# Moving the scatter of an item's token rows in a mixture-of-experts loop from behind the first gate-up product to between flips and gather

## The chip, the cores and the metric

The kernel runs on one core of a Trainium2 chip. The metric is the device time of one execution in microseconds (us). The core's engines run side by side and are ordered by semaphores: TensorE (PE, with its weight loads shown as PEld), VectorE (DVE), ScalarE (ACT), GpSimd (POOL) and SyncE (SP, which here issues the large transfers). Sixteen DMA engines move the data.

## What is computed

The reference is one layer of a diffusion backbone for 256 latent tokens of width 1024: a modulated RMSNorm, a combined projection into a gated linear attention and a short convolution, an output projection, a second RMSNorm, then a mixture of 32 experts of which each token picks 4, and a final RMSNorm. The part around the change is the mixture of experts:

```python
def expert_block(args):
    tok, e = args
    gu = x_pad[tok] @ w_gu[e] + b_gu[e]
    gate = jnp.minimum(gu[:, 0::2], SWIGLU_LIMIT)
    up = jnp.clip(gu[:, 1::2], -SWIGLU_LIMIT, SWIGLU_LIMIT)
    act = (up + 1.0) * (gate * jax.nn.sigmoid(SWIGLU_ALPHA * gate))
    return act @ w_dn[e] + b_dn[e]
...
y = jnp.zeros((n_tok + 1, d), hn.dtype).at[slot_tok].add(y_slots.reshape(n_slots, d) * slot_w[:, None])
```

## The kernel before, in words

Everything up to the router is done ahead of the expert loop. The loop then works through items: an item is one expert with up to 64 of its tokens. With the inputs used here there are 33 items for 32 experts, so one expert has two items. In the text the first item of that expert is called A and the second B. The order of the work of each engine is written out by hand, and the engines wait for one another by counting semaphores.

**Weights.** An expert's weights are six tiles of 2048 KB: four of the gate-up weights (`ring_gu`, tiles 0 to 3) and two of the down weights (`ring_dn`, the fifth and sixth tile). Each has one slot in SBUF, so there is room for one expert. SP issues the transfers in the loop of lines 442 to 452, tile by tile and in order; each waits until the tile of the expert before it in the same slot has been used by that expert's last item: line 447 for tile 3, line 449 for the sixth tile, line 451 for the others.

**PE's order within an item** (lines 1624 to 1658). Gate-up product of tile 0 (`gate_up(0)`, line 1591), then the scatter of the item before (`scatter(False)`, line 1637; its matmuls are line 1576), gate-up products of tiles 1 and 2, the turn of the picks (lines 1643 to 1649), gate-up product of tile 3, the two flips (`flip`, line 1606, transposes of the gate-up rows), the gather of the next item's tokens (`gather`, line 1567), and the two halves of the down product (`down`, line 1617). A gate-up product shows in the trace as 16 matmul records, the down product's two halves as 32, a scatter as 8 and a gather as 48.

**What the scatter needs.** `put` is the transposed pick matrix of an item: which of the 64 rows goes to which token. PE makes it in a bank of PSUM (the turn), ScalarE copies it out to SBUF (`put` and the weight column `slot_w`, lines 717 and 718). `y_tok` holds the item's down product, weighted; VectorE writes it from the down product's bank (line 1153) when the down product is done and `slot_w` is there. The scatter multiplies `put` and `y_tok` into four PSUM banks that hold the sum over all items. The scatter of the last item (`scatter(True)`, line 1679) stands behind the loop.

**Between flips and down product.** VectorE adds the bias to the flipped rows and clamps them (`clamp`, lines 1157 to 1169), ScalarE takes the sigmoid (line 714), VectorE multiplies (`activate`, lines 1171 to 1180) and so writes `act_st`, for which the down product waits. Each of these is done for two halves.

**ScalarE's order within an item** (lines 716 to 724): the copies of `put` and `slot_w`, the copies of the two halves of the gate-up rows out of PSUM (`rows`), the first sigmoid, the copy of the gathered tokens (`xs_out`), the second sigmoid.

**PSUM.** There are eight banks. The gate-up product uses banks 0 and 1, the down product bank 2, the sum over the items banks 4 to 7. The turned picks use bank 3, as does the first flip; the second flip uses bank 0, the gather bank 1.

Of the kernel before, what the change touches and what calls it, by code (L numbers as in the profile page):

```python
# [18 lines left out]
SEQ = 256  # L19
# [143 lines left out]
def hybrid_layer(nc, x, c, ctx_tok, c_ctx, w_ada, b_ada, norm1_w, w_in, a_up_f, a_bias_f, a_up_b, a_bias_b,  # L163
# [3 lines left out]
    with ExitStack() as stack:  # L167
# [91 lines left out]
        put = at("put", [P, SEQ])  # L259
        slot_w = at("slot_w", [P, 1])  # L260
# [51 lines left out]
        bank = [stack.enter_context(nc.psum_tensor(f"bank{b}", [P, NT], F32)) for b in range(8)]  # L312
        gu_ps = bank[0:2]
        dn_ps = bank[2]
        turn_ps = bank[3]
        acc = bank[4:8]
        gather_ps = gu_ps[1]
        flip_ps = [bank[3], gu_ps[0]]
# [1 line left out]
        def sem(name):  # L320
            return stack.enter_context(nc.semaphore(name))

        def sems(name, n):
# [37 lines left out]
        rows_out, flipped = sem("gu_rows_out"), sem("flipped")  # L361
        biased, gate_c, up_c, sig_done, gated_s, act_ready = (
            sem(n) for n in ("gu_biased", "gate_clamped", "up_clamped", "sigmoid", "gated", "act_ready"))
        scattered, turned, put_ready, slot_w_ready = (
            sem(n) for n in ("scattered", "pick_turned", "put_ready", "slot_w_ready"))
        pick_ready, pickw_ready = sem("pick_ready"), sem("pick_w_ready")
        gathered, xs_ready = sem("gathered"), sem("xs_ready")
        y_s = sem("y_tok_ready")
# [191 lines left out]
        def _(act):  # L560
            def copy(o, i):
                return act.activation(o, i, ACT.Copy)  # L562
# [63 lines left out]
            for t in range(2):  # L626
# [4 lines left out]
                for d in range(2):  # L631
                    last = CH - 1 if d == 0 else 0
# [74 lines left out]
            def item(i, i2, i4):  # L707
                def rows(n):
                    act.wait_ge(gu_full, i4 + 2 * n + 2)
                    copy(gu_rows[:, n, :], gu_ps[n][:, :]).then_inc(rows_out, 1)  # L710

                def sigmoid(n):
                    act.wait_ge(gate_c, i2 + n + 1)
                    act.activation(sig[:, n], gu_c[:, n, 0:2, :], ACT.Sigmoid, scale=ALPHA).then_inc(sig_done, 1)  # L714

                act.wait_ge(turned, i + 1)
                copy(put[:, :], turn_ps[:, 0:SEQ]).then_inc(put_ready, 1)
                copy(slot_w[:, :], turn_ps[:, SEQ:SEQ + 1]).then_inc(slot_w_ready, 1)
                rows(0)
                rows(1)  # L720
                sigmoid(0)
                act.wait_ge(gathered, i + 2)
                xs_out()
                sigmoid(1)

            act.wait_ge(gathered, 1)
            xs_out()
# [3 lines left out]
            with act.Fori(0, GROUPS) as g:  # L731
                with act.If(g * GROUP + 1 < n_items):
                    with act.Fori(0, GROUP) as r:
                        i = act.snap(g * GROUP + r + 1)
# [484 lines left out]
        def _(pe):  # L1219
# [26 lines left out]
            for g in range(4):  # L1246
                pe.wait_ge(diag_done, g + 1)
                for half in range(2):
                    ps = await_bank(pe, f"xT{g}{half}")
                    for k in range(4):  # L1250
                        cols = slice((4 * half + k) * P, (4 * half + k + 1) * P)
                        ins = pe.matmul(ps[:, k * P:(k + 1) * P], (h1, ctx_rows)[g // 2][:, g % 2, cols], diag[:, g, :],  # L1252
                                        start=True, stop=True)
# [85 lines left out]
            for g in range(4):  # L1339
                pe.wait_ge(la_ready, g + 1)  # L1340
                ps = await_bank(pe, f"kp{g}")
                for d in range(2):
                    ins = pe.matmul(ps[:, d * QK:(d + 1) * QK], beyond[:, d, :], la[:, g, d * QK:(d + 1) * QK],
                                    start=True, stop=True)
                filled(ins, f"kp{g}")
            ps = await_bank(pe, "dec")
            for g in (2, 3):
                for dp in range(4):
                    col = 8 * (g - 2) + 2 * dp
                    ins = pe.matmul(ps[:, col:col + 2], la[:, g, dp * P:(dp + 1) * P], in_chunk[:, :],  # L1350
                                    start=True, stop=True)
            filled(ins, "dec")
            for t in range(2):
                ps = await_bank(pe, f"bT{t}")
                for dp in range(4):
                    ins = pe.matmul(ps[:, dp * P:(dp + 1) * P], la[:, t, dp * P:(dp + 1) * P], up_to[:, dp // 2, :],
                                    start=True, stop=True)
# [204 lines left out]
            def gather():  # L1562

                for k in range(KC):
                    for t in range(2):
                        for part in range(3):
                            ins = pe.matmul(gather_ps[:, k * TOK:(k + 1) * TOK], hn2_parts[:, t, part, k // 2 * 2 * P + k % 2:(k // 2 + 1) * 2 * P:2],  # L1567
                                            pick[:, t, 0:TOK], start=(t == 0 and part == 0),
                                            stop=(t == 1 and part == 2))
                ins.then_inc(gathered, 1)  # L1570

            def scatter(last):
                for t in range(2):
                    for h in range(2):
                        rows = slice(h * TOK, (h + 1) * TOK)
                        ins = pe.matmul(acc[2 * t + h][:, :], put[rows, t * P:(t + 1) * P], y_tok[rows, :],  # L1576
                                        start=False, stop=last, skip_group_check=True)
                        if last:
                            ins.then_inc(scattered, 1)

            def item(i, i2, here):
                first = isinstance(i, int)

                def gate_up(j):

                    pe.wait_ge(landed[j], here[j])
                    for n in range(2):
                        for c in range(GU_K):
                            for h in range(2):
                                cols = ring_gu[:, j, c, n * HALF:(n + 1) * HALF]  # L1590
                                ins = pe.matmul(gu_ps[n][h * TOK:(h + 1) * TOK, :], xs[:, GU_K * j + c, :],  # L1591
                                                cols.rearrange("p (a b) -> p a b", b=8)[:, :, 4 * h:4 * h + 4],
                                                start=(j == 0 and c == 0),
                                                stop=(j == GU - 1 and c == GU_K - 1),
                                                skip_group_check=True)
                                if c == GU_K - 1 and j == GU - 1:
                                    ins.then_inc(gu_full, 1)
                                elif c == GU_K - 1 and n == 1:
                                    ins.then_inc(used[j], 1)

                def flip(n):

                    pe.wait_ge(rows_out, i2 + n + 1)
                    for q in range(4):
                        low = q % 2 * 2 + q // 2
                        ins = pe.transpose(flip_ps[n][:, q * P:(q + 1) * P],  # L1606
                                           gu_rows[:, n, low:low + NT - 3:4], ident[:, :])
                    ins.then_inc(flipped, 1)

                def down(n):  # L1610

                    pe.wait_ge(landed[GU + n], here[GU + n])
                    pe.wait_ge(act_ready, i2 + n + 1)
                    for c in range(DN_K):
                        for h in range(2):
                            k = DN_K * n + c
                            ins = pe.matmul(dn_ps[h * TOK:(h + 1) * TOK, :],  # L1617
                                            act_st[:, DN_K * n + c % 2 * 2 + c // 2, :],
                                            ring_dn[:, n, c, h * NT:(h + 1) * NT],
                                            start=(k == 0), stop=(k == KC - 1), skip_group_check=True)  # L1620
                            if c == DN_K - 1:
                                ins.then_inc(dn_full if n else used[GU], 1)

                pe.wait_ge(xs_ready, i + 1)
                gate_up(0)
                if first:
                    table_jobs_1()
                    gate_up(1)
                    table_jobs_2()
                    gate_up(2)  # L1630
                    bias_base()
                    after_read(pe, "items")
                    after_read(pe, "turn")
                else:
                    pe.wait_ge(put_ready, i)
                    pe.wait_ge(y_s, i)
                    scatter(False)
                    gate_up(1)
                    gate_up(2)

                pe.wait_ge(pick_ready, 2 * i + 2)
                pe.wait_ge(pickw_ready, 2 * i + 2)
                for t in range(2):
                    pe.matmul(turn_ps[:, t * P:(t + 1) * P], pick[:, t, :], ident_bf[:, :],
                              start=True, stop=True)
                for t in range(2):
                    ins = pe.matmul(turn_ps[:, SEQ:SEQ + 1], pick_w[:, t, :], ones[:, 0:1],  # L1647
                                    start=(t == 0), stop=(t == 1))
                ins.then_inc(turned, 1)
                gate_up(3)  # L1650
                pe.wait_ge(put_ready, i + 1)
                pe.wait_ge(slot_w_ready, i + 1)
                flip(0)
                flip(1)
                pe.wait_ge(pick_ready, 2 * i + 4)
                gather()
                down(0)
                down(1)

# [9 lines left out]
            with pe.Fori(0, GROUPS) as g:  # L1669
                with pe.If(g * GROUP + 1 < n_items):  # L1670
                    with pe.Fori(0, GROUP) as r:
                        i = pe.snap(g * GROUP + r + 1)
# [35 lines left out]
```

## Time and profile before

| | us |
|---|---|
| median of 3 runs | 1190.75 |
| lowest and highest run | 1190.02 and 1191.06 |
| the profiled execution, its own time | 1188.78 |
| its span in the profile | 1187.0 |
| busy in it: PE | 1098.6 (93%) |
| busy in it: PE weight loads | 505.0 (43%) |
| busy in it: VectorE | 313.2 (26%) |
| busy in it: ScalarE | 159.1 (13%) |
| busy in it: GpSimd | 31.4 (3%) |

The profile is one execution. The span is the time that the trace covers; the execution's own time has a little around it. Busy times are of an engine's own instructions, and PE's are modelled from pipelined matmuls, so a busy PE isn't PE at its peak. Of 452.34 MB that the DMA engines move in all, 447.76 MB go through the queue that SP issues to. A window is a stretch of the span, with each engine's busy time in it, the clock that TensorE was granted (1.00 is full), the busy share of the 16 DMA engines (it can read slightly over 1) and the rate that they moved. The chain of waits goes back from the last instruction, at each step to what released it.

### The profile page before, as it was taken

To read this page: it belongs to the slowest core of one execution; us is meant where nothing else is said; L and a number is where in the kernel's file an instruction comes from. 1 tells how busy PE (TensorE), PEld (TensorE's weight loads), DVE (VectorE), ACT (ScalarE), POOL (GpSimd) and SP (SyncE) were. 2 spreads that over 40 slices of the span, in tenths; PEclk is the share of its full clock that TensorE was granted. 3 is DMA by queue.
4 is the path that set the end of the run, shared out by engine and by line. 5 is a ranking of instruction groups with operands and counts; after the bars stand their busy time and mean duration, and the time that the engine had idled before them with its cause. 6 is when DMAs were issued, how large, how long until landed. Compare 5 with 4: busy or idle time off the path is not lost.

```text
span 1187.0 us, 17618 instructions
## 1 busy us (share of the span) xinstructions
PE 1098.6 (93%) x6785; PEld 505.0 (43%) x6786; DVE 313.2 (26%) x768; ACT 159.1 (13%) x345; POOL 31.4 (3%) x69
## 2 busy tenths in 40 slices
PE   5999999899999999999999999999999999999996
PEld 4545884543343344333333343444333333333332
DVE  2287554621111112111111122111211111111113
ACT  4132101300000001100111011000000000000002
POOL 2310001100000000000000000000000000000000
PEclk9999999899999999999999999999999999999999
DMA  9999381379999999999999969999999999999995
GB/s 352 361 371 363 117 318 31 148 324 427 430 427 430 427 430 427 430 427 430 427 430 427 430 239 415 431 427 430 427 430 427 430 427 430 427 430 427 430 427 209
DMA packets 51363, 452.34 MB, mean 381 GB/s; under 512 B 4072, under 2 KB 4288, under 8 KB 26736
## 3 DMA queue, kind: packets, MB, share of 16 engines
q1 hardware_dynamic: 49600, 447.76, 90.5%
q0 software_dynamic: 1632, 4.28, 1.2%
q8 instruction: 13, 0.21, 0.1%
q10 hardware_dynamic: 112, 0.04, 0.0%
q14 instruction: 6, 0.05, 0.0%
HBM read 451.01 MB, written 1.05 MB: 381 GB/s over the span
## 4 chain that ended last, share of the span: by engine, by line
PE 59%; DMA 33%; DVE 5%; issue 1%; ACT 1%; DVEq 0%; ACTq 0%; SPq 0%
DMA ring_gu<-in_w_gu_dram 32%; PE bank L1591 26%; PE bank L1617 11%; PE bank L1400 4%; PE bank L1226 3%; PE bank L1576 3%; PE bank L1457 2%; DVE gu_b L1161 2%; PE bank L1301 2%; PE bank L1606 1%; DVE gu_c L1168 1%; PE bank L1252 1%; DVE act_st L1178 1%; PE bank L1262 1%; PE bank L1647 1%
## 5 line engine op out<-in xcount | busy, mean ns | idle before, releaser
L1591 PE MATMUL bank<-ring_gu,xs 128*64 128x512 f32 x2112 | 479.6, 598 | 18.8 <-DMA ring_gu<-in_w_gu_dram 18.2
L1591 PEld LDWEIGHTS bank<-ring_gu,xs 128*64 128x64 f32 x2112 | 148.0, 137 | 310.9 <-issue 256.3
L1617 PE MATMUL bank<-ring_dn,act_st 128*64 128x512 f32 x1056 | 233.9, 595 | 40.5 <-DVE act_st L1178 40.5
L1617 PEld LDWEIGHTS bank<-ring_dn,act_st 128*64 128x64 f32 x1056 | 87.4, 137 | 161.9 <-issue 161.9
L1145 DVE TENSOR_SCALAR pick<-slot_no,item_pos 128x128 bf16<-128x128 f32 x66 | 18.7, 284 | 413.6 <-PE bank L1647 413.6
L562 ACT ACTIVATE put<-bank 128x256 f32<-128x256 f32 x33 | 12.7, 383 | 682.7 <-PE bank L1647 682.7
L1153 DVE SCALAR_TENSOR_TENSOR y_tok<-bank,slot_w,g2h 128x512 f32<-128x512 f32 x33 | 24.8, 750 | 213.9 <-PE bank L1617 213.9
L1161 DVE TENSOR_TENSOR gu_b<-bank,bias_e 128x512 f32<-128x512 f32 x66 | 45.4, 688 | 119.3 <-PE bank L1606 119.3
L1576 PE MATMUL bank<-y_tok,put 64*128 64x512 f32 x264 | 65.6, 615 | 0.9 <-DVE y_tok L1153 0.9
L1567 PE MATMUL bank<-pick,hn_parts 128*128 128x64 bf16 x1632 | 53.2, 193 | 0.8 <-DVE pick L1100 0.8
L1567 PEld LDWEIGHTS bank<-pick,hn_parts 128*128 128x128 bf16 x1632 | 52.6, 98 | 1.3 <-DVE pick L1100 0.9
L562 ACT ACTIVATE gu_rows<-bank 128x512 f32<-128x512 f32 x66 | 39.4, 597 | 97.0 <-PE bank L1591 97.0
L1606 PEld LDWEIGHTS bank<-ident,gu_rows 128*128 128x128 f32 x264 | 37.0, 210 | 34.5 <-issue 26.8
L1606 PE MATMUL bank<-ident,gu_rows 128*128 128x128 f32 x264 | 49.5, 310 | 1.4
L1400 PE MATMUL bank<-hnT,ring 128*128 128x256 f32 x192 | 42.8, 381 | 0.2 <-DVE states L913 0.2
L1226 PE MATMUL bank<-ring,hnT 128*128 128x512 f32 x96 | 41.9, 592 | 0.0
L1576 PEld LDWEIGHTS bank<-y_tok,put 64*128 64x128 f32 x264 | 22.8, 186 | 43.2 <-issue 43.2
L1400 PEld LDWEIGHTS bank<-hnT,ring 128*128 128x128 f32 x192 | 36.1, 190 | 6.6 <-issue 2.0
L714 ACT ACTIVATE sig<-gu_c 128x256 f32<-128x256 f32 x66 | 27.2, 413 | 39.5 <-DVE gu_c L1166 39.5
L1178 DVE SCALAR_TENSOR_TENSOR act_st<-gu_c,gated 128x256 f32<-128x256 f32 x66 | 28.0, 425 | 2.2
L1457 PE MATMUL bank<-ring,yT 128*128 128x512 f32 x64 | 28.0, 596 | 0.2 <-ACT yT L562 0.2
L1226 PEld LDWEIGHTS bank<-ring,hnT 128*128 128x128 f32 x96 | 18.3, 190 | 22.9 <-issue 22.9
(277 smaller groups left out, 592.9 us busy)
## 6 DMA issues: line engine op xcount, KB each, us to landing
ring_gu<-in_w_gu_dram SPq DMA_DIRECT2D x128, 2048.0 KB, 22.3
ring_dn<-in_w_dn_dram SPq DMA_DIRECT2D x64, 2048.0 KB, 21.3
ring<-in_w_ada_dram SPq DMA_DIRECT2D x12, 2048.0 KB, 20.6
ring<-in_w_in_dram SPq DMA_DIRECT2D x6, 2048.0 KB, 17.4
ring<-in_w_out_dram SPq DMA_DIRECT2D x2, 2048.0 KB, 12.1
ada_bias<-in_b_ada_dram POOLq DMA_DIRECT2D x8, 256.0 KB, 6.1
h<-in_x_dram SPq DMA_DIRECT2D x2, 512.0 KB, 3.8
ctx_rows<-in_ctx_dram SPq DMA_DIRECT2D x2, 512.0 KB, 7.1
```

The source lines that it names most:

```text
L562: return act.activation(o, i, ACT.Copy)
L714: act.activation(sig[:, n], gu_c[:, n, 0:2, :], ACT.Sigmoid, scale=ALPHA).then_inc(sig_done, 1)
L1161: dve.tensor_tensor(b.rearrange("p q (h t) -> p (q h) t", h=2), flip_ps[n][:, :].rearrange("p (f t) -> p f t", f=8), bias_e[:, 8 * n:8 * n ...
L1178: dve.scalar_tensor_tensor(out=act_st[:, 4 * n:4 * n + 4, :].rearrange("p (f h) t -> p f (h t)", f=2), in0=gu_c[:, n, 2:4, :], scalar=1.0, ...
L1226: ins = pe.matmul(ps, lhs(k), ring[:, head_slot(t), k, cols], start=(k == 0), stop=(k == KC - 1))
L1400: ins = pe.matmul(ps[:, f * SEQ:(f + 1) * SEQ], ring[:, head_slot(t), k, (2 * half + f) * P:(2 * half + f + 1) * P], hnT[:, 0, k, :], star ...
L1457: ins = pe.matmul(ps[:, :], yT[:, k, t * P:(t + 1) * P], ring[:, head_slot(t_out), k, :], start=(k == 4), stop=(k == 3))
L1567: ins = pe.matmul(gather_ps[:, k * TOK:(k + 1) * TOK], hn2_parts[:, t, part, k // 2 * 2 * P + k % 2:(k // 2 + 1) * 2 * P:2], pick[:, t, 0: ...
L1576: ins = pe.matmul(acc[2 * t + h][:, :], put[rows, t * P:(t + 1) * P], y_tok[rows, :], start=False, stop=last, skip_group_check=True)
L1591: ins = pe.matmul(gu_ps[n][h * TOK:(h + 1) * TOK, :], xs[:, GU_K * j + c, :], cols.rearrange("p (a b) -> p a b", b=8)[:, :, 4 * h:4 * h + ...
L1606: ins = pe.transpose(flip_ps[n][:, q * P:(q + 1) * P], gu_rows[:, n, low:low + NT - 3:4], ident[:, :])
L1617: ins = pe.matmul(dn_ps[h * TOK:(h + 1) * TOK, :], act_st[:, DN_K * n + c % 2 * 2 + c // 2, :], ring_dn[:, n, c, h * NT:(h + 1) * NT], sta ...
```

## The change

The scatter of the item before moves from behind the first gate-up product to between the flips and the gather. So that the picks of the item before are still in `put` when it runs there, ScalarE now overwrites `put` later: its two copies move behind the second sigmoid, and a new semaphore, `put_free`, holds them until the scatter has read the old picks. The second sigmoid moves ahead of the copy of the gathered tokens. The turned picks stay in PSUM longer, past the first flip, so they no longer use bank 3, which the flip needs, but bank 2, that of the down product. With that, the wait of PE for the copies moves from ahead of the flips to ahead of the down product, and PE waits for `y_tok` (VectorE has then read the down product's bank) ahead of the turn.

```diff
--- before.py
+++ after.py
@@ -312,7 +312,7 @@
         bank = [stack.enter_context(nc.psum_tensor(f"bank{b}", [P, NT], F32)) for b in range(8)]
         gu_ps = bank[0:2]
         dn_ps = bank[2]
-        turn_ps = bank[3]
+        turn_ps = bank[2]
         acc = bank[4:8]
         gather_ps = gu_ps[1]
         flip_ps = [bank[3], gu_ps[0]]
@@ -361,6 +361,7 @@
         rows_out, flipped = sem("gu_rows_out"), sem("flipped")
         biased, gate_c, up_c, sig_done, gated_s, act_ready = (
             sem(n) for n in ("gu_biased", "gate_clamped", "up_clamped", "sigmoid", "gated", "act_ready"))
+        put_free = sem("put_free")
         scattered, turned, put_ready, slot_w_ready = (
             sem(n) for n in ("scattered", "pick_turned", "put_ready", "slot_w_ready"))
         pick_ready, pickw_ready = sem("pick_ready"), sem("pick_w_ready")
@@ -713,15 +714,17 @@
                     act.wait_ge(gate_c, i2 + n + 1)
                     act.activation(sig[:, n], gu_c[:, n, 0:2, :], ACT.Sigmoid, scale=ALPHA).then_inc(sig_done, 1)
 
-                act.wait_ge(turned, i + 1)
-                copy(put[:, :], turn_ps[:, 0:SEQ]).then_inc(put_ready, 1)
-                copy(slot_w[:, :], turn_ps[:, SEQ:SEQ + 1]).then_inc(slot_w_ready, 1)
                 rows(0)
                 rows(1)
                 sigmoid(0)
+                sigmoid(1)
+                act.wait_ge(turned, i + 1)
+                if not isinstance(i, int):
+                    act.wait_ge(put_free, i)
+                copy(put[:, :], turn_ps[:, 0:SEQ]).then_inc(put_ready, 1)
+                copy(slot_w[:, :], turn_ps[:, SEQ:SEQ + 1]).then_inc(slot_w_ready, 1)
                 act.wait_ge(gathered, i + 2)
                 xs_out()
-                sigmoid(1)
 
             act.wait_ge(gathered, 1)
             xs_out()
@@ -1577,6 +1580,8 @@
                                         start=False, stop=last, skip_group_check=True)
                         if last:
                             ins.then_inc(scattered, 1)
+                if not last:
+                    ins.then_inc(put_free, 1)
 
             def item(i, i2, here):
                 first = isinstance(i, int)
@@ -1632,11 +1637,9 @@
                     after_read(pe, "items")
                     after_read(pe, "turn")
                 else:
-                    pe.wait_ge(put_ready, i)
-                    pe.wait_ge(y_s, i)
-                    scatter(False)
                     gate_up(1)
                     gate_up(2)
+                    pe.wait_ge(y_s, i)
 
                 pe.wait_ge(pick_ready, 2 * i + 2)
                 pe.wait_ge(pickw_ready, 2 * i + 2)
@@ -1648,12 +1651,15 @@
                                     start=(t == 0), stop=(t == 1))
                 ins.then_inc(turned, 1)
                 gate_up(3)
+                flip(0)
+                flip(1)
+                if not first:
+                    pe.wait_ge(put_ready, i)
+                    scatter(False)
+                pe.wait_ge(pick_ready, 2 * i + 4)
+                gather()
                 pe.wait_ge(put_ready, i + 1)
                 pe.wait_ge(slot_w_ready, i + 1)
-                flip(0)
-                flip(1)
-                pe.wait_ge(pick_ready, 2 * i + 4)
-                gather()
                 down(0)
                 down(1)
```

## Rows read from the trace of the kernel before

**Rows 1.** Windows of the expert loop; columns: engines' busy time, granted clock, DMA share, GB/s.

```profile
300.00:470.00 170.00, 162.37 (x1016) 68.21 (x1014) 33.29 (x90) 17.75 (x42) 0.00 (x0) 1.00 1.01 428
730.00:925.00 195.00, 186.10 (x1168) 78.38 (x1166) 38.84 (x105) 20.71 (x49) 0.00 (x0) 1.00 1.01 429
960.00:1140.00 180.00, 164.13 (x1054) 67.09 (x1052) 35.88 (x97) 19.33 (x46) 0.00 (x0) 1.00 1.01 428
```

**Rows 2.** Chain of waits in the expert loop: start us, us, what.

```profile
269.07 1.92 PE bank L1576 x8
...
463.36 1.92 PE bank L1576 x8
...
501.50 3.71 PE bank L1591 x16
505.36 25.46 DMA ring_gu<-in_w_gu_dram
530.86 3.70 PE bank L1591 x16
...
695.96 1.92 PE bank L1576 x8
...
918.00 1.92 PE bank L1576 x8
...
956.67 3.70 PE bank L1591 x16
```

**Rows 3.** Windows around the expert with two items, columns as in group 1.

```profile
685.00:697.00 12.00, 11.56 (x54) 4.67 (x56) 1.80 (x4) 0.14 (x1) 0.00 (x0) 1.00 0.03 11
702.00:705.00 3.00, 3.00 (x17) 0.90 (x13) 0.00 (x0) 0.00 (x0) 0.00 (x0) 1.00 0.97 322
715.00:725.00 10.00, 10.00 (x48) 3.91 (x46) 0.75 (x1) 0.00 (x0) 0.00 (x0) 1.00 0.95 375
```

**Rows 4.** Timeline of SP's queue: start us, us, queue, line, operation, tiles, count.

```profile
243.03 0.88 SPq L418 DMA_DIRECT2D ring_gu<-in_w_gu_dram  x2
...
262.38 0.33 SPq L418 DMA_DIRECT2D ring_dn<-in_w_dn_dram  x1
...
696.13 0.34 SPq L418 DMA_DIRECT2D ring_gu<-in_w_gu_dram  x1
...
701.66 0.33 SPq L418 DMA_DIRECT2D ring_gu<-in_w_gu_dram  x1
...
717.02 0.33 SPq L418 DMA_DIRECT2D ring_dn<-in_w_dn_dram  x1
```

**Rows 5.** Timeline of item A; in brackets idle time before, and its releaser.

```profile
677.09 0.38 ACT L562 ACTIVATE put<-bank 128x256 f32<-128x256 f32 x1 [21.31 <-PE bank L1647]
...
677.37 0.17 ACT L562 ACTIVATE slot_w<-bank 128x1 f32<-128x1 f32 x1
...
677.68 3.65 PE L1591 MATMUL bank<-ring_gu,xs 128*64 128x512 f32 x16 [0.63 <-DMA ring_gu<-in_w_gu_dram]
...
681.26 1.54 PE L1606 MATMUL bank<-ident,gu_rows 128*128 128x128 f32 x8
...
682.52 1.56 PEld L1567 LDWEIGHTS bank<-pick,hn_parts 128*128 128x128 bf16 x48
...
684.00 0.29 DVE L1166 TENSOR_SCALAR gu_c<-gu_b 128x256 f32<-128x256 f32 x1
...
684.74 0.41 ACT L714 ACTIVATE sig<-gu_c 128x256 f32<-128x256 f32 x1
...
685.44 7.09 PE L1617 MATMUL bank<-ring_dn,act_st 128*64 128x512 f32 x32 [1.23 <-DVE act_st L1178]
```

**Rows 6.** Timeline of the last item: its down product.

```profile
1169.99 7.09 PE L1617 MATMUL bank<-ring_dn,act_st 128*64 128x512 f32 x32 [1.23 <-DVE act_st L1178]
```

**Rows 7.** Timeline of the first item: its last gate-up product.

```profile
249.43 5.11 PE L1591 MATMUL bank<-ring_gu,xs 128*64 128x512 f32 x16
```

**Rows 8.** Window inside that product, columns as in group 1.

```profile
250.00:252.00 2.00, 2.00 (x6) 0.47 (x4) 0.63 (x3) 0.00 (x0) 0.00 (x0) 0.50 0.97 418
```

## Prediction, made before the changed kernel ran

> **What bounds the kernel now.** I began with busy times by stretch of the expert loop, because an average over the span mixes two paces. In all three stretches the DMA engines are full: share 1.01, 428 to 429 GB/s, whether PE sets the pace of the items or not [rows 1]. So the loop moves its weights at one rate throughout.
>
> The chain of waits shows the two paces [rows 2]. From the scatter at 269.07 us to the one at 463.36 are 7 periods, (463.36 - 269.07)/7 = 27.76 us each: PE follows PE. From 501.50 to 530.86 an item takes 29.36 us, and the chain passes through a weight transfer of 25.46 us. From 695.96 to 918.00 PE leads again, 8 periods of 27.76 us, and from 956.67 to the end the transfers do. PE can run faster than its weights arrive only because it has a stock of up to one expert (six tiles). It eats 1.6 us of that stock per item, and when it is gone it waits. Six tiles of 2048 KB in 29.36 us are 4.89 us per tile, 428 GB/s.
>
> A shorter item therefore pays only where the stream itself stands still. There is one such place after the start of the loop. 33 items run on 32 experts: one expert has two items (A, then B), and while A and most of B's first product run no slot comes free. From 685 to 697 us the DMA engines move 11 GB/s; then they refill with two more dips, 322 GB/s in 702 to 705 and 375 in 715 to 725 [rows 3].
>
> The issue times explain the dips [rows 4]. Tile 0 is issued at 696.13, behind B's first gate-up product. Tile 1 follows at 701.66, 5.53 us later, although a tile lasts 4.89, because the scatter stands between the first and the second gate-up product. The fifth tile (first of the down weights) follows at 717.02, a lag of 20.89 us against 4 x 4.89 = 19.57. At the start of the loop the same lag is 262.38 - 243.03 = 19.35.
>
> What did the dips cost? From the first issue to the fourth tile of the ninth expert on, the first stretch takes 501.50 - 243.03 = 258.47 us, the second 956.67 - 696.13 = 260.54 [rows 2, 4]. The same bytes: the dips cost **2.07 us**.
>
> **The change, part by part.** Scatter: 8 matmul records, 1.92 us in the chain [rows 2]. It issues no DMA, and no queue's program (SP, POOL) is edited; but SP waits on PE's products, so tile issues shift with it.
>
> (1) Out of the place behind gate-up 0: gate-up 1, 2, the turn and gate-up 3 each come 1.92 us earlier, when PE leads.
>
> (2) Into the place between flips and gather. Now the gather's loads start at 682.52 and the down product at 685.44, after 1.23 us in which PE waits for the activation, which comes from ScalarE's sigmoid and VectorE [rows 5]. Neither waits for the scatter. The scatter fills the 1.23 us and overhangs by 1.92 - 1.23 = **0.69 us**. Bounds: 0 (all hidden) and 1.92 (nothing hidden, if the down product gets a later cause). I take 0.69, as the wait that it fills stands in the row itself. A period where PE leads becomes 27.76 - 1.92 + 0.69 = 26.53 us; that is worth nothing where the stream is full [rows 1, 2], it only ends the stock sooner.
>
> (3) The copies of the turned picks (0.38 and 0.17 us [rows 5]) go behind the second sigmoid, wait for the scatter to have read the old picks, and hold up the down product, since they now leave its own bank. In A: the second clamped gate ends at 684.00 + 0.29 = 684.29; the second sigmoid, no longer behind the copy of the gathered tokens, ends by about 684.75; the scatter ends at 682.52 + 1.92 = 684.44; the copies by about 685.3. The gather ends at 682.52 + 1.92 + 1.56 = 686.0, so the down product never waits for them: cost 0, some 0.7 us of cover. Queued behind the new wait on ScalarE are only these copies and the copy of the gathered tokens, which is done by about 686.8 and is needed at 693. VectorE's order is untouched. The wait for the token rows, which the scatter had and the turn now has, stands two products later than before: 0. The scatter's own wait, for the copy of the old picks, was met in the item before. The flips no longer wait for the copies; those were over 4 us early (677.37 against 681.26), so this gains nothing.
>
> (4) Where it lands. **Item A's own chain** to the end of B's first gate-up product is 0.69 us longer, so the refill starts 0.69 us later: +0.69. **The refill**: tile 1 now follows tile 0 after 5.53 - 1.92 = 3.61 us, below 4.89, so its dip goes; the fifth after 20.89 - 1.92 + 0.69 = 19.66, which is 0.31 later than the 19.35 of the start. Of the 2.07 us I count 0.31 as kept: -1.76. Bounds: nothing comes back (0), all does (-2.07). **The last item** has no transfer left to wait for, and its scatter of the item before, formerly free, now stands ahead of its down product, where the wait is again 1.23 us [rows 6]: +0.69. **The first item** has no scatter to fill its wait, but the copies: without the scatter A's would end by 685.3, just ahead of its down product at 685.44 [rows 5], so 0.
>
> Sum: 0.69 - 1.76 + 0.69 = -0.38 us. Against the profiled execution (1188.78 us, span 1187.0) that gives 1188.4; this execution lies 1.97 us below the median of the three runs, 1190.75, so the median becomes 1190.4. A measurement of this kernel can tell some 0.2% (2.4 us) from no change, so I forecast **no change**.
>
> **A rule that speaks against it.** With the scatter gone from between the products, PE will wait for tiles 1, 2 and 3 in a row where the stream leads. The nearest row for the clock is in the first item: from 250 to 252 us the granted clock is 0.50, the lower of the two levels (1.2 against 2.4 GHz), after the small products of the tables and the bias base, and the gate-up product there takes 5.11 us instead of 3.65 [rows 5, 7, 8]. In the stretch led by the transfers it is 1.00 today [rows 1]. The Trainium skill, "TensorE: Matmul & The Clock Gate", section "HAM oscillation — how this bites in real kernels", says that a wait for a transfer between bursts of matmuls can lower the clock, so that every next burst starts slow. By that rule these items would lose, as in the last rival; in the row of today's waits they don't [rows 1].
>
> **The rivals.**
> Faster: PE's pace counts. For it: in 15 whole periods the chain goes through PE [rows 2]. It would give 15 x 1.23 = 18.5 us, 1172. Against it: the stream is as full there as elsewhere [rows 1], and the stock gained is only waited off later. 4%.
>
> Slower: the scatter hides nothing. If the down product is held by the copies or the activation by as much as the scatter lasts, the overhang is 1.92 us at both places. The fifth tile's lag is 20.89 then, its excess over 19.35 1.54: 1.92 + 1.92 - 2.07 + 1.54 = +3.31, 1194.1 us. In general the sum is 2d - 2.07 + (d - 0.38), with d the overhang, and it passes 2.4 us from d = 1.6. Against it: 0.7 us of cover in the row times of (3). 6%.
>
> Slower by the clock: one fall costs 5.11 - 3.65 = 1.46 us [rows 5, 7]. The items led by transfers have 29.36 - 26.53 = 2.83 us to spare, so one fall per item is hidden; with three, 1.55 us per item over some 20 such items (more than now, as the stock ends sooner) gives 31 us, 1221. Against it: PE's work per item is unchanged there, so its waits only change places. 4%. This is what the rule named above would do here.
>
> The change does not do what it says: the tiles' issues don't move up and the dips stay, if SP is held by something else than the products. Then only twice 0.69 is left, 1192.1, still no change that can be told; it is inside the forecast's bounds.
>
> **How the numbers follow.** The forecast with its own bounds on the dips and the overhang has 86%: it runs from all of the dips back and no overhang (-2.07, 1188.7) to nothing back and 0.69 twice (+1.38, 1192.1). Adding the 6% case takes the range to 1194.1. Faster by over 0.2%: the 4% and 1% of mishap; slower: 6 + 4 + 1 = 11%; same: 84%.
>
> **What would show it.** Scatter directly behind the flips, the wait ahead of the down product gone, and the down product some 0.7 us later after the flips than now. Periods of about 26.5 us where PE leads, fewer of them, and 29.36 after; DMA share unchanged. The standstill about 0.7 us longer, the dip at 702 to 705 gone, the second one small. From the fourth tile's last landing to the end 0.7 us more. Wrong if the down product waits for the copy of the turned picks, if the granted clock leaves 1.00 in the items led by transfers, if the dips stay, or if the stream's rate moves.

## The result

Over 15 runs of each kernel the changed one takes 1188.38 us in the median (1186.94 to 1189.70), the kernel before 1190.61 (1188.07 to 1192.43). The ratio is 0.9986, with a 95% interval of 0.9979 to 0.9992: 1.7 us faster, between 1.0 and 2.5. (The two medians are 2.2 us apart; the text goes by the ratio, which has an interval.) The prediction called anything within 0.2% no change; the result lies inside that, on the faster side, and the runs are many enough to tell it from 1. The forecast sum was -0.38 us. The scatter's overhang and the places where it is paid are as forecast; what the refill gives back was put too small, 1.76 us where 2.98 were read.

The profiled execution of the changed kernel has a span of 1186.4 us. Windows of the expert loop, columns as in [rows 1]:

```profile
300.00:470.00 170.00, 161.47 (x1006) 63.39 (x1004) 33.28 (x90) 18.42 (x42) 0.00 (x0) 1.00 1.01 428
...
730.00:925.00 195.00, 187.28 (x1171) 73.76 (x1167) 38.84 (x105) 21.50 (x49) 0.00 (x0) 1.00 1.01 429
960.00:1140.00 180.00, 165.09 (x1056) 64.80 (x1055) 36.89 (x100) 19.70 (x46) 0.00 (x0) 1.00 1.01 428
```

The rates are those of [rows 1] to the digit, and the granted clock is 1.00. The chain of waits of the changed kernel (start us, us, what; line 1579 is the scatter, 1596 the gate-up product, 1611 the flips, 1570 the gather, 1622 the down product):

```profile
308.94 1.92 PE bank L1579 x8
...
335.35 1.92 PE bank L1579 x8
...
384.88 3.70 PE bank L1596 x16
388.74 25.50 DMA ring_gu<-in_w_gu_dram
414.28 3.70 PE bank L1596 x16
...
678.56 3.65 PE bank L1596 x16
682.21 0.68 PE bank L1611 x4
682.93 0.75 PE bank L1611 x4
683.68 1.92 PE bank L1579 x8
685.60 1.51 PE bank L1570 x48
687.11 7.02 PE bank L1622 x32
694.12 10.30 PE bank L1596 x48
...
955.33 3.71 PE bank L1596 x16
...
1160.88 3.65 PE bank L1596 x16
```

Where PE leads, an item takes 335.35 - 308.94 = 26.41 us in place of 27.76. But the first product that the chain reaches through a weight transfer now starts at 384.88 us, not at 501.50 [rows 2]: the stock is eaten sooner, and then an item takes 29.4 us as before. PE's 1.35 us per item are waited off.

In A, from 678.56, the chain now runs through PE alone: flips, scatter, gather, down product, with no wait between. The timeline of the same place has ScalarE's copies of the turned picks and the start of the down product, and below them the down product of the last item:

```profile
685.71 0.39 ACT L563 ACTIVATE put<-bank 128x256 f32<-128x256 f32 x1
...
685.99 0.17 ACT L563 ACTIVATE slot_w<-bank 128x1 f32<-128x1 f32 x1
...
687.04 7.09 PE L1622 MATMUL bank<-ring_dn,act_st 128*64 128x512 f32 x32
...
1169.36 7.09 PE L1622 MATMUL bank<-ring_dn,act_st 128*64 128x512 f32 x32
```

The copies of the turned picks end at 686.16, 0.9 us before the down product starts; it waits for nothing. From the start of A's last gate-up product to that of its down product are 8.48 us, where [rows 5] have 7.76: an overhang of 0.72 us. In the last item the same two starts are at 1160.88 and 1169.36, again 8.48 us apart.

SP's issues of the changed kernel (first tile of the loop and its fifth; then tile 0, tile 1 and the fifth behind the standstill):

```profile
242.33 0.88 SPq L419 DMA_DIRECT2D ring_gu<-in_w_gu_dram  x2
...
263.30 0.33 SPq L419 DMA_DIRECT2D ring_dn<-in_w_dn_dram  x1
...
697.77 0.34 SPq L419 DMA_DIRECT2D ring_gu<-in_w_gu_dram  x1
...
701.20 0.33 SPq L419 DMA_DIRECT2D ring_gu<-in_w_gu_dram  x1
...
717.30 0.33 SPq L419 DMA_DIRECT2D ring_dn<-in_w_dn_dram  x1
```

Tile 1 follows tile 0 after 3.43 us in place of 5.53, the fifth tile after 19.53 in place of 20.89 [rows 4]. The windows of the standstill and of the two places where [rows 3] show dips:

```profile
686.00:698.00 12.00, 12.00 (x90) 4.77 (x88) 1.68 (x4) 0.75 (x3) 0.00 (x0) 1.00 0.02 7
702.00:705.00 3.00, 3.00 (x20) 1.21 (x16) 0.00 (x0) 0.00 (x0) 0.00 (x0) 1.00 1.01 431
715.00:725.00 10.00, 10.00 (x48) 3.31 (x46) 0.75 (x1) 0.00 (x0) 0.00 (x0) 1.00 1.00 426
```

431 and 426 GB/s where 322 and 375 stood: both dips are gone.

**The sum by stages.** From A's last gate-up product to the issue of tile 0: 697.77 - 678.56 = 19.21 us against 696.13 - 677.68 = 18.45 [rows 4, 5], +0.76. From that issue to the fourth tile of the ninth expert on: 955.33 - 697.77 = 257.56 against 260.54, -2.98. At the end +0.72. Together -1.50 us, inside the measured 1.0 to 2.5 us faster. The profiled spans differ by only 0.6 us because of something else: in this execution the stretch from the loop's first issue to A's last gate-up product takes 678.56 - 242.33 = 436.23 us against 677.68 - 243.03 = 434.65, 1.58 more. That goes with a longer fall of the clock in the first item, taken up with the experiments.

### The profile page after: what moved, and what is told of

It reads as the page before. It is cut to its first block, busy times and chain, and to the rows that moved or that the text cites. A ratio compares the mean times of both kernels' runs of the same rounds, so it can differ in the third digit from the quotient of the medians.

```text
span 1186.4 us, 17618 instructions
## 1 busy us (share of the span) xinstructions
PE 1102.4 (93%) x6785; PEld 488.7 (41%) x6786; DVE 313.2 (26%) x768; ACT 162.5 (14%) x345; POOL 31.4 (3%) x69
## 4 chain that ended last, share of the span: by engine, by line
DMA 50%; PE 47%; DVE 1%; ACT 1%; issue 1%; SPq 0%; ACTq 0%; DVEq 0%
DMA ring_gu<-in_w_gu_dram 49%; PE bank L1596 19%; PE bank L1622 6%; PE bank L1403 4%; PE bank L1229 3%; PE bank L1460 2%; PE bank L1304 2%; PE bank L1579 2%; PE bank L1570 1%; PE bank L1611 1%; PE bank L1255 1%; PE bank L1265 1%; PE bank L1247 1%; PE bank L1437 0%; PE bank L1289 0%
## 5 line engine op out<-in xcount | busy, mean ns | idle before, releaser
L1622 PEld LDWEIGHTS bank<-ring_dn,act_st 128*64 128x64 f32 x1056 | 73.3, 137 | 134.4 <-issue 131.5
L1570 PEld LDWEIGHTS bank<-pick,hn_parts 128*128 128x128 bf16 x1632 | 49.6, 98 | 25.2 <-issue 24.2
L1177 DVE TENSOR_TENSOR gated<-gu_c,sig 128x256 f32<-128x256 f32 x66 | 27.6, 418 | 0.0
```

The source lines that it names most:

```text
L1177: dve.tensor_tensor(gated[:, n], gu_c[:, n, 0:2, :], sig[:, n], ALU.mult)\
L1622: ins = pe.matmul(dn_ps[h * TOK:(h + 1) * TOK, :], act_st[:, DN_K * n + c % 2 * 2 + c // 2, :], ring_dn[:, n, c, h * NT:(h + 1) * NT], sta ...
```

## The experiments

All are edits of the changed kernel, unless said otherwise, and are compared with runs of the kernel before on the same chip. The changed kernel was not run beside them, so an edit is compared with it only through these ratios.

**The copies without the move.** The scatter goes back behind the first gate-up product; ScalarE's new order, the new semaphore and the bank stay.

```diff
 else:
+    pe.wait_ge(put_ready, i)
+    pe.wait_ge(y_s, i)
+    scatter(False)
     gate_up(1)
     gate_up(2)
-    pe.wait_ge(y_s, i)
...
-if not first:
-    pe.wait_ge(put_ready, i)
-    scatter(False)
```

> The scatter stands behind the first gate-up product again; the later copies, their new order on ScalarE and the down product's bank stay as in the changed kernel. Theory (the refill's dips against the overhang): nothing of the change's gain, within 0.7 us of the kernel before; tile 1 again about 5.5 us and the fifth tile about 20.9 us behind tile 0, the down product after a wait of about 1.2 us. Rival (the order on ScalarE, or the bank, makes the gain): about 1.7 us faster than before, as the changed kernel is.

Measured: 0.9999 (0.9990 to 1.0008), no gain. SP's issues, tile 0, tile 1 and the fifth with the sixth:

```profile
695.87 0.34 SPq L419 DMA_DIRECT2D ring_gu<-in_w_gu_dram  x1
...
701.40 0.33 SPq L419 DMA_DIRECT2D ring_gu<-in_w_gu_dram  x1
...
716.75 3.77 SPq L419 DMA_DIRECT2D ring_dn<-in_w_dn_dram  x2
```

Lags of 5.53 and 20.88 us: the old pattern, and the old time. So ScalarE's order and the bank are not where the gain is from; by the interval they are free to within 1.2 us.

**The scatter behind the second product.** Neither ahead of tile 1's release nor in A's chain.

```diff
 else:
     gate_up(1)
+    pe.wait_ge(put_ready, i)
+    pe.wait_ge(y_s, i)
+    scatter(False)
     gate_up(2)
-    pe.wait_ge(y_s, i)
...
-if not first:
-    pe.wait_ge(put_ready, i)
-    scatter(False)
```

> The scatter stands between the second and the third gate-up product. Theory: tile 1 follows tile 0 after 3.6 us and the first dip is gone; the fifth tile still follows after 20.9 us, 1.3 us later than a full stream wants, so the second dip stays; no overhang in A and in the last item. Of the 2.98 us that the dips cost (260.54 against 257.56 us) some 1.3 to 1.7 come back: 1.3 to 1.7 us faster than before. Rival (PE's shorter period makes the gain): the period stays 27.76 us, so no gain, 0 us.

Measured: 0.9990 (0.9981 to 0.9999), 1.2 us faster, a little under the 1.3 to 1.7 expected. The issues:

```profile
697.11 0.34 SPq L419 DMA_DIRECT2D ring_gu<-in_w_gu_dram  x1
...
700.54 0.33 SPq L419 DMA_DIRECT2D ring_gu<-in_w_gu_dram  x1
...
717.99 0.33 SPq L419 DMA_DIRECT2D ring_dn<-in_w_dn_dram  x1
```

Tile 1 comes after 3.43 us, the fifth after 20.88. In its profile the ninth expert's fourth gate-up product starts at 956.93 us, 259.82 behind tile 0's issue, only 0.72 less than the 260.54 of before. PE's work per item and its wait ahead of the down product (1.23 us) are those of before, and still there is a gain, though a small one whose interval almost reaches 1: it speaks against PE's shorter period as the cause, and for the refill.

**The scatter split.** Two of its four products behind the second gate-up product, two behind the flips.

```diff
-def scatter(last):
-    for t in range(2):
+def scatter(last, halves=(0, 1)):
+    for t in halves:
...
-    if not last:
+    if not last and 1 in halves:
         ins.then_inc(put_free, 1)
...
 gate_up(1)
+pe.wait_ge(put_ready, i)
+pe.wait_ge(y_s, i)
+scatter(False, (0,))
 gate_up(2)
-pe.wait_ge(y_s, i)
...
-    scatter(False)
+    scatter(False, (1,))
```

> The scatter is split: two of its four products between the second and third gate-up product, two between flips and gather. Theory: the late half of 0.96 us fits into the wait of 1.23 us, so no overhang in A and at the end; tile 1 after 3.6 us, the fifth tile after 20.89 - 0.96 = 19.93, 0.36 late: -2.98 + 0.4 = 2.6 us faster than before, about 1 us faster than the changed kernel. Rival (PE's period makes the gain): the period falls by 0.96 instead of 1.35 us, so 0.7 of the change's 1.7 us, 1.2 us faster than before.

Measured: 0.9985 (0.9976 to 0.9994), 1.8 us faster, 0.8 less than the 2.6 expected, which the interval (0.7 to 2.9) still holds; the rival's 1.2 lies in it too, so this time alone doesn't decide. In its chain of waits the late half fits:

```profile
680.49 3.65 PE bank L1596 x16
...
685.61 1.06 PE bank L1579 x4
...
688.24 7.09 PE bank L1622 x32
```

688.24 - 680.49 = 7.75 us from the last gate-up product to the down product, the 7.76 of [rows 5]: half a scatter has no overhang. In the last item it is 7.76 too (1162.25 to 1170.01). Tile 0 is issued at 698.94, the fifth tile at 718.96: a lag of 20.02. From tile 0's issue to the ninth expert's fourth tile are 257.76 us (to 956.70), so by the stages of its profile this order is 2.78 us faster than before: more than the 1.8 us of the runs, though inside their interval.

**The gather twice.** One more gather, without its signal, 1.51 us of PE's work between scatter and down product.

```diff
-def gather():
+def gather(signal=True):
...
-    ins.then_inc(gathered, 1)
+    if signal:
+        ins.then_inc(gathered, 1)
...
 pe.wait_ge(pick_ready, 2 * i + 4)
+if not first:
+    gather(False)
 gather()
```

> The changed kernel with the gather done twice in every item but the first, 1.51 us more of PE's work between scatter and down product. Theory: A's chain +1.51, the last item +1.51, and the fifth tile follows after 19.5 + 1.5 = 21.0 us, so a dip of some 1.5 us is back: 4.5 us slower than the changed kernel, 2.8 us slower than before. Rival (work there is hidden by the transfers everywhere): as the changed kernel, 1.7 us faster than before. Rival (PE's period counts in 15 periods): over 20 us slower than the changed kernel.

Measured: 1.0027 (1.0015 to 1.0039), 3.2 us slower than before; 2.8 was expected. A's last gate-up product, the issues of tile 0 and the fifth tile, and the last item's last gate-up product and down product (here lines 1597 and 1623):

```profile
679.71 3.65 PE bank L1597 x16
...
700.32 0.34 SPq L419 DMA_DIRECT2D ring_gu<-in_w_gu_dram  x1
...
721.25 0.33 SPq L419 DMA_DIRECT2D ring_dn<-in_w_dn_dram  x1
...
1165.25 3.65 PE L1597 MATMUL bank<-ring_gu,xs 128*64 128x512 f32 x16 [0.64 <-DMA ring_gu<-in_w_gu_dram]
...
1175.13 7.09 PE L1623 MATMUL bank<-ring_dn,act_st 128*64 128x512 f32 x32
```

This is the run that decides most. Work at this place is paid in A's chain (20.61 us in place of 19.21 from A's last gate-up product to tile 0's issue) and at the end (9.88 in place of 8.48), and again in the refill, where the fifth tile now lags by 20.93 us. It isn't hidden by the transfers everywhere, nor paid in every item, which would have been over 20 us.

**How much stream each order loses.** One window of 60 us from the issue of tile 0 behind the standstill, columns as in [rows 1]; first the kernel before, then in order the changed kernel, the scatter behind the second product, the split and the gather twice:

```profile
696.13:756.13 60.00, 57.45 (x354) 23.84 (x354) 11.10 (x30) 5.92 (x14) 0.00 (x0) 1.00 0.98 404
```

```profile
697.77:757.77 60.00, 59.91 (x370) 23.77 (x366) 11.10 (x30) 6.14 (x14) 0.00 (x0) 1.00 0.99 417
```

```profile
697.11:757.11 60.00, 57.45 (x354) 24.51 (x352) 11.08 (x30) 5.70 (x14) 0.00 (x0) 1.00 0.98 407
```

```profile
698.94:758.94 60.00, 59.78 (x362) 24.72 (x360) 11.09 (x30) 5.91 (x14) 0.00 (x0) 1.00 0.99 414
```

```profile
700.32:760.32 60.00, 59.91 (x452) 25.43 (x450) 11.09 (x30) 6.14 (x14) 0.00 (x0) 1.00 0.98 408
```

At 428 GB/s a deficit of 1 GB/s over 60 us is 0.14 us. Against the changed kernel the kernel before loses 13 GB/s, 1.8 us; the scatter behind the second product 10, 1.4 us; the split 3, 0.4 us; the gather twice 9, 1.3 us. The fifth tile's lags are 20.89, 20.88, 20.02 and 20.93 us, and four tiles at full rate last 19.57. The losses are close to the excess of that lag (1.3, 1.3, 0.45 and 1.4 us); only the kernel before, which has the first dip too, loses 0.5 us more. So the two dips don't add in full: taking away only the first brings back 0.4 us of stream, because the tiles then flow sooner and wait longer for the fifth.

In bytes the refill's gain is 1.8 us; by the landing of the ninth expert's fourth tile it is 2.98. The rest is in how far apart the parts of a tile land. The Trainium skill, "DMA: Bandwidth & Descriptors", section "Why a DMA increments its semaphore by 16 and not by 1", says that a transfer runs on up to 16 engines that finish independently, and that only the full count means that all has landed. The trace agrees: it has, for every tile, the 16 times at which the transfer raises the tile's semaphore. For that fourth tile they go from 954.13 to 956.63 us in the kernel before, a spread of 2.50 us, and from 954.53 to 955.28 in the changed one, 0.75. Counted from tile 0's issue their mean is 258.57 against 257.02 us, 1.55 less; the last, for which PE waits, is 260.50 against 257.51. So some 1.4 of the 2.98 us are a smaller spread. These are the spreads in us of the fourth and the fifth tile behind the standstill, and of that tile in the ninth expert:

| kernel | lag of the fifth tile | fourth tile | fifth tile | ninth expert |
|---|---|---|---|---|
| before | 20.89 | 0.57 | 2.56 | 2.50 |
| copies without the move | 20.88 | 0.66 | 3.12 | 2.93 |
| scatter behind the second product | 20.88 | 0.75 | 2.18 | 1.94 |
| gather twice | 20.93 | 1.01 | 1.80 | 1.58 |
| split | 20.02 | 0.57 | 0.59 | 0.61 |
| changed | 19.53 | 0.86 | 0.63 | 0.75 |

Where the fifth tile lags by some 20.9 us the parts of the tiles come apart with it, and they stay apart to the last item (2.50 us there in the kernel before, 0.75 in the changed one); where it lags by 20.02 or less they don't. Why a late tile pulls the parts apart stays open. It isn't the only thing that does: at the loop's start the spread grows from 1.06 to 1.73 us with the fifth tile in the kernel before, at a lag of 19.35.

**One item per expert.** In the kernel before and in the changed one the limit above which an expert gets a second item is raised. This leaves out the tokens of one expert beyond its first 64, and with them item B.

```diff
-made(pool.iota(limits[:, :], pattern=[[TOK, 3]], base=TOK, channel_multiplier=0, **exact))
+made(pool.iota(limits[:, :], pattern=[[TOK, 3]], base=TOK * 10, channel_multiplier=0, **exact))
```

> The kernel before with one item per expert: the limit at which an expert gets a second item is raised, so the tokens of one expert beyond its first 64 are left out, and there are 32 items. Theory: the standstill (12 us) and the dips behind it (2.98 us) are gone, about 15 us faster than the kernel before. This run is the base of the next one.

> The changed kernel with one item per expert, the same tokens left out. Theory: without a standstill there are no dips to give back and no item A; what is left of the change is the overhang in the last item, so 0.76 us slower than the kernel before with one item per expert, about 14.2 us faster than the kernel before. Rival (the gain has to do with PE's period or with ScalarE's order, not with the refill): still 1.7 us faster than the kernel before with one item per expert, about 16.7 us faster than the kernel before.

Measured: 0.9878 (0.9863 to 0.9894) and 0.9885 (0.9870 to 0.9900) of the kernel before, 14.5 and 13.7 us faster. The standstill and its dips were worth the 15 us expected. Without them the change gains nothing that can be seen: 0.8 us slower, as the theory has it, but with four runs each (those of the kernel before two at 1174 and two at 1177 us) the two intervals overlap widely, and the rival's 1.7 us faster isn't excluded by the times alone. The profiles decide more. From the loop's first issue to the last item's last gate-up product they have 1150.68 - 244.51 = 906.17 us and 1149.28 - 244.43 = 904.85; the 1.32 us between them go with the first item's clock, whose fall is long in the first of these profiles and short in the second (see below), and leave next to nothing for PE's shorter period. The last items show the overhang. Their last gate-up product and down product, the kernel before with 32 items first:

```profile
1150.68 3.65 PE L1591 MATMUL bank<-ring_gu,xs 128*64 128x512 f32 x16 [0.62 <-DMA ring_gu<-in_w_gu_dram]
...
1158.44 7.09 PE L1617 MATMUL bank<-ring_dn,act_st 128*64 128x512 f32 x32 [1.23 <-DVE act_st L1178]
```

```profile
1149.28 3.65 PE L1596 MATMUL bank<-ring_gu,xs 128*64 128x512 f32 x16 [0.62 <-DMA ring_gu<-in_w_gu_dram]
...
1157.76 7.09 PE L1622 MATMUL bank<-ring_dn,act_st 128*64 128x512 f32 x32
```

7.76 against 8.48 us: the overhang at the end is there without the double expert.

**The clock in the first item.** The bias base, eight small products ahead of the first item's turn, moves behind that item's down product.

```diff
 gate_up(2)
-bias_base()
...
 down(1)
+if first:
+    bias_base()
```

> The changed kernel with the bias base (eight small products, 3.7 us, in the first item ahead of the turn) moved behind the first item's down product. Theory: in the profile of the changed kernel the first item's fifth tile follows after 20.97 us because the clock falls behind the bias base and the last gate-up product takes 6.36 us; with the bias base gone from there the lag is under 17 us and the stretch from the first issue to A's fourth tile goes from 434.6 to 436.2 us down to about 433.7: 0.9 to 2.5 us faster than the changed kernel, 2.6 to 4.2 us faster than before. Rival (the first item's lag costs nothing, or the fall moves along and costs the same in the next item): as the changed kernel, 1.7 us faster than before.

Measured: 0.9987 (0.9978 to 0.9996), 1.5 us faster than before, no more than the change has. Half of the expectation held. The last gate-up product of the first item in the changed kernel, and then in this one:

```profile
249.11 6.36 PE L1596 MATMUL bank<-ring_gu,xs 128*64 128x512 f32 x16
```

```profile
245.34 3.65 PE L1596 MATMUL bank<-ring_gu,xs 128*64 128x512 f32 x16
```

With the bias base elsewhere the clock doesn't fall in this profile: 3.65 us, and the fifth tile is issued 14.07 us behind the first. But the stretch up to A's last gate-up product takes 434.69 us, no less than the 434.65 of the kernel before. So a short fall (5.11 us [rows 7]) cost nothing to begin with. With a long one the stretch is longer: in the changed kernel's profile the product took 6.36 us, the fifth tile's lag was 20.97 us, and the stretch 436.23; in the split's and the gather twice's (6.45 and 6.57 us) it was 436.21 and 436.32, and in those of the copies without the move and of the scatter behind the second product (5.13 and 5.00 us) 434.69 and 434.91. The times of this run don't show the cost, though: without the fall they are no shorter than the changed kernel's. Why stays open. The long fall is not the change's doing. The profiles of the copies without the move and of the changed kernel with one item per expert have short ones (5.13 and 5.35 us), that of the kernel before with one item per expert a long one (6.50 us). In the profiles it is a difference between executions of some 1.5 us, about as large as the change's effect, and a reason why single profiles are a poor measure of it.

**Split and later bias base together.**

> The split scatter together with the later bias base. Theory: both gains add, the overhangs are gone: 3.5 to 5 us faster than the kernel before, faster than the changed kernel and than the later bias base alone by about 1 us. Rival (both act on the same place, the stream's start): no more than the later bias base alone.

Measured: 0.9978 (0.9969 to 0.9987), 2.6 us faster than the kernel before, 1186.41 us in the median; the 3.5 us expected are just inside the interval, the 5 are not. It has the lowest ratio of the kernels here that leave out no tokens and is clearly faster than the kernel before. Its median is 1.1 us below that of the later bias base alone (1187.53), as expected, but the intervals overlap, as they do against the changed kernel (0.9986), so neither step is settled.

## Why the prediction came out as it did

**What bounds the loop.** Right. The rate of the stream is the same at either pace of PE, and 1.35 us less per item where PE leads went into an earlier end of its lead, not into the time.

**The overhang.** Right: 0.69 us forecast, 0.72 measured in A and in the last item (0.76 in A up to the issue). The down product doesn't wait for the copies of the turned picks; they end 0.9 us ahead of it, 0.7 was forecast. The copies alone change nothing, as the first experiment shows.

**The refill, the step that missed in size.** The text counted 2.07 us for the dips and kept 0.31 of them: -1.76. It was -2.98. Both parts of that term were wrong. First, 2.07 came from comparing the stretch behind the standstill with the one at the loop's start, as if that one were undisturbed. It isn't: there the parts of the tiles land 1.73 us apart from the fifth tile on, and the changed kernel does the same nine experts in 257.56 us where the start took 258.47. How far apart a tile's parts land was not in the prediction at all. Second, the 0.31 us came from a lag of 19.35 at the start taken as the limit. The limit is four tiles at full rate, 19.57, and the fifth tile's lag became 19.53, so nothing was kept. (The forecast lags, 3.61 and 19.66, were a little long, as tile 1 came 2.10 us sooner and not 1.92.) With -2.98 and the measured overhangs the sum is -1.50; that it comes within 0.2 us of the measured -1.7 is in part luck, as that has an interval of 1.5 us.

**The first item.** The text put its cost at 0 by the copies' cover, and the down product indeed starts on the activation there. That the first item's clock, cited for another purpose, can make the stretch behind it 1.5 us longer in one execution than in another was not seen.

**The rivals.** PE's pace as the bound: out; no run moves by the periods. The scatter hiding nothing (1194.1): out, the overhang is 0.72 and not 1.92. The clock: out. In the stretch led by the transfers PE now waits for tiles 1, 2 and 3, 0.56, 1.24 and 0.64 us in the last item (the third ahead of the product at 1160.88):

```profile
1151.09 3.65 PE L1596 MATMUL bank<-ring_gu,xs 128*64 128x512 f32 x16 [0.56 <-DMA ring_gu<-in_w_gu_dram]
...
1155.98 3.65 PE L1596 MATMUL bank<-ring_gu,xs 128*64 128x512 f32 x16 [1.24 <-DMA ring_gu<-in_w_gu_dram]
```

The granted clock stays at 1.00, from 960 to 1140 us and up to that product. The Trainium skill, "TensorE: Matmul & The Clock Gate", section "HAM oscillation — how this bites in real kernels", has waits for transfers lower the clock, in a kernel whose waits are longer than these; no run here shows such a fall.

## What to carry to other kernels

Where a stream of transfers is the bound, an engine's shorter period is worth nothing by itself; look for the places where the stream stands still or refills, and ask of each move in an engine's order which slot it frees earlier or later there. In a refill compare each slot's release with the time that the transfers ahead of it last: the largest excess is close to the loss, and removing a smaller one brings little back. A tile that came late can also leave the parts of the later ones landing further apart, here to the end of the kernel, and a product waits for the last part. Work moved out of a hidden place into a chain that nothing hides is paid at each such place once, here in one item of 33 and at the end, and a piece that just fits the wait there is not (7.75 us from gate-up to down product in place of 8.48), though the runs of the split (1.8 us) and of the whole (1.7 us) don't tell the two apart.

## What the runs showed that was not expected

The clock's fall in the first item lasts shorter or longer from execution to execution of the same instructions: the same gate-up product took 5.00 to 5.35 us in some profiles and 6.36 to 6.57 in others, and 3.65 where the small products ahead of it were moved away. The runs of one kernel spread over 2.8 to 4.4 us, so an effect of 1.7 us took 15 runs to be told. The first item is not the only place that differs: the loop's first issue stands between 242.33 and 244.57 us in the ten profiles.
